# The halo products of a two-branch decoder layer: which operand is stationary

## What was changed

The weights become the stationary side and the two tokens the moving one. For each channel half i the 16 chunks k are accumulated into two columns of b22(q), with the channels on the partitions: 32 matmuls of 128x128 weights and 2 moving columns in place of 16 matmuls of 128x2 weights and 256 moving columns. ScalarE copies the first result (128x4) to XHS, now in STAT; VectorE's product at L759 of the kernel before writes straight into the first two columns of HB[0] and HB[1] through the view HBH. The two turning matmuls, the two copies of ScalarE and the identity go; the fourth product of the second halo's quad and conv1 now wait for VectorE (s_hd).

```diff
--- before.py
+++ after.py
@@ -100,7 +100,7 @@
     w_out_d = nc.dram_tensor("w_out", [4, 128, 8192], F32, kind="ExternalInput").ap()
     wsT_d = nc.dram_tensor("wsT", [128, 8 * 128], F32, kind="ExternalInput").ap()
     bs_t = nc.dram_tensor("bs", [8, 128], F32, kind="ExternalInput")
-    pp_d = nc.dram_tensor("pp", [128, 130], F32, kind="ExternalInput").ap()
+    pp_d = nc.dram_tensor("pp", [128, 128], F32, kind="ExternalInput").ap()
     lng_t = nc.dram_tensor("lng", [1, D], F32, kind="ExternalInput")
     lnb_t = nc.dram_tensor("lnb", [1, D], F32, kind="ExternalInput")
     out_d = nc.dram_tensor("out", [TOK, D], F32, kind="ExternalOutput").ap()
@@ -159,8 +159,7 @@
     SZ = [view(T_O + 30720 + i * 2048, 2048, F32) for i in range(2)]
     HB = [view(T_O + i * 8200, 8200, F32) for i in range(2)]
     TMP = view(T_O + 16400, 4096, F32)
-    XHS = arena[0:2, T_O + 34816:T_O + 35840].bitcast(F32)
-    HHS = arena[0:2, T_O + 35840:T_O + 36864].bitcast(F32)
+    HBH = view(T_O, 16400, F32, "p (c t) -> p c t", c=2)[:, :, 0:2]
     GT = [view(T_O + i * 8192, 8192, F32, "p (s t) -> p s t", s=4) for i in range(2)]
     OG = [[view(T_O + (1 - b) * 16384 + r * 8192, 8192, F32, "p (s t) -> p s t", s=4) for r in range(2)] for b in range(2)]
     MGT = view(T_O + 32768, 4096, BF16, "p (c t f) -> p c t f", c=2, t=2)
@@ -172,9 +171,9 @@
     LNG = view(T_O, 8192, F32)
     LNB = view(T_O + 8192, 8192, F32)
 
-    PP = view(PP_O, 520, F32)
-    ID2 = arena[0:2, PP_O + 512:PP_O + 520].bitcast(F32)
+    PP = view(PP_O, 512, F32)
     STAT = view(ST_O, 2048, F32)
+    XHS = STAT[:, 160:164]
     XHALO = view(XH_O, 64, BF16, "p (k t) -> p k t", k=KC)
 
     S_WSF = view(16384, 4096, F32, "p (h t) -> p h t", h=8)
@@ -317,9 +316,9 @@
                 m.then_inc(s_mp, 1)
 
         def halo_rows(q, w):
-            for k in range(KC):
-                rhs = RAW[w % 3].rearrange("p (j i k c) -> p j k i c", j=2, i=2, k=8)[:, k % 2, k // 2]
-                m = e.matmul(b22(q)[0:2, 0:256].rearrange("p (i c) -> p i c", i=2), XHALO[:, k, :], rhs, start=(k == 0), stop=(k == KC - 1))
+            for i in range(2):
+                for k in range(KC):
+                    m = e.matmul(b22(q)[:, 2 * i:2 * i + 2], plain(w, i, k % 2)[:, k // 2, :], XHALO[:, k, :], start=(k == 0), stop=(k == KC - 1))
             m.then_inc(s_hp, 1)
 
         def quad(q):
@@ -351,11 +350,6 @@
             if ysrc:
                 e.wait_ge(s_yb[s][3], ysrc)
             product(b12(q), plain(w, 0, 0), XR[s][3])
-            if second_halo:
-                e.wait_ge(s_hd, j + 1)
-                for i in range(2):
-                    m = e.matmul(b22(q)[:, 2 * i:2 * i + 2], HHS[:, i * 128:(i + 1) * 128], ID2, start=True, stop=True)
-                m.then_inc(s_hp, 1)
             if q >= 2:
                 e.wait_ge(s_con, 4 * (q - 2) + 4)
             else:
@@ -367,9 +361,9 @@
             if q < 2:
                 e.wait_ge(s_gv, 128) if q == 0 else e.wait_ge(s_mx, 64)
             if first_halo:
-                e.wait_ge(s_ha, 3 * j + 1)
+                e.wait_ge(s_ha, j + 1)
             if second_halo:
-                e.wait_ge(s_ha, 3 * j + 3)
+                e.wait_ge(s_hd, j + 1)
             if ysrc:
                 e.wait_ge(s_yb[s][5], ysrc)
             e.wait_ge(s_ws, 5 * (w - NV) + 3)
@@ -474,9 +468,9 @@
             for tp in range(2):
                 q = q_b(j, 0, tp)
                 if tp == 0:
-                    e.wait_ge(s_hp, 3 * j + 1)
+                    e.wait_ge(s_hp, 2 * j + 1)
                     e.wait_ge(s_hd, j)
-                    e.activation(out=XHS, in_=b22(q)[0:2, 0:256], func=AF.Copy).then_inc(s_ha, 1)
+                    e.activation(out=XHS, in_=b22(q)[:, 0:4], func=AF.Copy).then_inc(s_ha, 1)
                 second(q)
                 for k, (c, t) in enumerate(TILES):
                     tile_done(q, k)
@@ -486,11 +480,7 @@
             for tp in range(2):
                 q = q_b(j, 1, tp)
                 second(q)
-                if tp == 0:
-                    e.wait_ge(s_hp, 3 * j + 3)
-                    for c in range(2):
-                        e.activation(out=HB[c][:, 0:2], in_=b22(q)[:, 2 * c:2 * c + 2], func=AF.Copy).then_inc(s_ha, 1)
-                else:
+                if tp == 1:
                     last_tap(j, 0, 0)
                 last_tap(j, tp, 1)
             second(q_b(j, 2, 0))
@@ -754,9 +744,10 @@
             c11(q)
 
             q, w = q_b(j, 1, 0), w_b(j, 2)
-            e.wait_ge(s_hp, 3 * j + 2)
-            e.wait_ge(s_ha, 3 * j + 1)
-            e.tensor_tensor(out=HHS, in0=XHS, in1=b22(q)[0:2, 0:256], op=ALU.mult).then_inc(s_hd, 1)
+            e.wait_ge(s_hp, 2 * j + 2)
+            e.wait_ge(s_ha, j + 1)
+            e.tensor_tensor(out=HBH, in0=XHS.rearrange("p (c t) -> p c t", c=2),
+                            in1=b22(q)[:, 0:4].rearrange("p (c t) -> p c t", c=2), op=ALU.mult).then_inc(s_hd, 1)
             t32(q)
             t321(q)
             wsum(w, 0)
@@ -1163,7 +1154,7 @@
     w_out0 = f(f(w_out[0]).reshape(16, 128, 4, 512).transpose(2, 1, 0, 3)).reshape(4, 128, 8192)
     wsT = f(np.transpose(np.asarray(w_s[0], np.float32), (2, 0, 1)).reshape(128, 8 * 128))
     bs = f(b_s[0])
-    pp = np.zeros((128, 130), np.float32)
+    pp = np.zeros((128, 128), np.float32)
     pp[:, 0:16] = np.asarray(ln_v_g[0], np.float32).reshape(16, 128).T
     pp[:, 16:32] = np.asarray(ln_v_b[0], np.float32).reshape(16, 128).T
     cw = np.asarray(conv_w[0], np.float32)
@@ -1171,7 +1162,6 @@
         pp[:, 32 + k * 16:48 + k * 16] = cw[k].reshape(16, 128).T
     pp[:, 80:96] = np.asarray(conv_b[0], np.float32).reshape(16, 128).T
     pp[:, 96:128] = np.asarray(b_gate[0], np.float32).reshape(32, 128).T
-    pp[0, 128] = pp[1, 129] = 1.0
     lng = f(np.asarray(ln_g[0], np.float32).reshape(1, D))
     lnb = f(np.asarray(ln_b[0], np.float32).reshape(1, D))
 
```

## The program it belongs to

```python
p = x @ W_in                 # columns [uA | vA | zA | xB | cB | bB | zB | gA | gB]
h = cB * xB
hp = pad(h, 2 tokens ahead)  # causal: tap k reads t-(2-k)
conv = conv_b + conv_w[0]*hp[0:s] + conv_w[1]*hp[1:1+s] + conv_w[2]*hp[2:2+s]
yb = bB * conv * silu(zB)
```

## Baseline

| | us |
|---|---|
| median of 3 runs | 2568.26 |
| lowest, highest | 2563.82, 2940.23 |
| the profiled execution, its own time | 2564.56 |
| its span on core 7 | 2563.0 |
| the spans of the eight cores | 2543.3 to 2563.0 |

### One profiled run, no edit

One profiled execution on the slowest core, in us unless ns is written; L12 is line 12 of the kernel. 1 busy time (PEld: TensorE's weight loads), 2 busy tenths in 40 slices (PEclk: granted clock), 3 DMA queues, 4 the chain that ended last, 5 costly groups with the idle time before them and its releaser, 6 DMA issues.

```text
span 2563.0 us, 38175 instructions; the slowest of 8 cores (2543.3 to 2563.0 us)
## 1 busy us (share of the span) xinstructions
PE 2458.3 (96%) x12580; PEld 1221.6 (48%) x12580; DVE 1680.8 (66%) x2749; ACT 506.4 (20%) x797; POOL 350.8 (14%) x313
## 2 busy tenths in 40 slices
PE   5999899999999999999999999999998986999998
PEld 4788644444444444444444444444443433444443
DVE  2577766766676876767768764444457865884755
ACT  1111133333322121121121222222210000000211
POOL 2111022122100000000000000000002212321432
PEclk9999899999999999999999999999999998999999
DMA  9844544644536454546352244554496696669542
GB/s 146 136 103 101 112 128 116 143 120 111 133 74 124 84 111 98 99 95 128 69 109 58 54 99 128 139 156 133 132 315 227 209 292 227 208 191 317 214 187 93
DMA packets 117262, 366.41 MB, mean 143 GB/s; under 512 B 8528, under 2 KB 61904, under 8 KB 87248
## 3 DMA queue, kind: packets, MB, share of 16 engines
q0 software_dynamic: 34256, 151.01, 29.9%
q1 hardware_dynamic: 78496, 183.07, 21.7%
q10 hardware_dynamic: 4320, 29.89, 3.5%
HBM read 368.13 MB, written 130.02 MB: 194 GB/s over the span
## 4 chain that ended last, share of the span: by engine, by line
PE 79%; DMA 12%; DVE 6%; issue 2%; POOL 1%; DVEq 0%; SPq 0%; ACT 0%; POOLq 0%; ACTq 0%
PE ps L284 69%; PE ps L415 7%; DMA mx_s<-arena 3%; DMA mg_s<-arena 3%; DVE arena L660 2%; DMA arena<-y_s 2%; DMA arena<-xT 2%; DVE arena L671 1%; DMA arena<-wo_s 1%; PE ps L322 1%; DMA arena<-wf_s 1%; DVE arena L562 1%; DVE arena L547 1%; POOL arena L986 1%; DVE arena L612 1%
## 5 line engine op out<-in xcount | busy, mean ns | idle before, releaser
L284 PE MATMUL ps<-arena 128*128 128x512 bf16 x8960 | 1950.3, 380 | 47.9 <-DVE arena L574 39.4
L284 PEld LDWEIGHTS ps<-arena 128*128 128x128 bf16 x8960 | 875.7, 98 | 1113.7 <-issue 72.4
L562 DVE TENSOR_TENSOR arena<-arena 128x1024 bf16<-128x1024 bf16 x480 | 342.9, 757 | 44.4 <-DMA arena<-wo_s 42.6
L301 PE MATMUL ps<-arena 128*128 128x256 bf16 x2048 | 237.4, 280 | 35.1 <-DMA arena<-xT 34.5
L301 PEld LDWEIGHTS ps<-arena 128*128 128x128 bf16 x2048 | 204.7, 100 | 64.9 <-issue 37.1
L415 PE MATMUL ps<-arena 128*128 128x512 bf16 x1024 | 223.0, 381 | 3.7 <-DMA arena<-wf_s 3.7
L425 ACT ACTIVATE arena<-ps 128x512 f32<-128x512 f32 x160 | 95.6, 597 | 629.2 <-PE ps L284 629.1
L912 POOL DMA_DIRECT2D arena<-w_q x64 | 34.8, 544 | 1168.5 <-PE ps L284 1140.7
L574 DVE TENSOR_TENSOR arena<-ps,arena 128x512 f32<-128x512 f32 x160 | 109.5, 684 | 124.0 <-PE ps L284 124.0
L579 DVE TENSOR_TENSOR arena<-arena,ps 128x512 f32<-128x512 f32 x160 | 110.0, 687 | 97.0 <-PE ps L284 85.9
L584 DVE TENSOR_TENSOR ps<-arena,ps 128x512 f32<-128x512 f32 x160 | 111.3, 696 | 83.1 <-PE ps L284 71.6
(11 more groups left out here) (65 smaller groups left out, 1057.6 us busy)
## 6 DMA issues: line engine op xcount, KB each, us to landing
arena<-w_q POOLq DMA_DIRECT2D x64, 1024.0 KB, 9.6
g_s<-arena SPq DMA_DIRECT2D x32, 1024.0 KB, 9.2
arena<-g_s SPq DMA_DIRECT2D x128, 256.0 KB, 5.2
arena<-wo_s POOLq DMA_DIRECT2D x32, 1024.0 KB, 9.0
y_s<-arena SPq DMA_DIRECT2D x32, 896.0 KB, 7.2
arena<-y_s ACTq DMA_DIRECT2D x28, 1024.0 KB, 19.7
mx_s<-arena SPq DMA_DIRECT2D x64, 256.0 KB, 4.3
arena<-mx_s SPq DMA_DIRECT2D x16, 1024.0 KB, 6.2
```

Source lines behind the costliest of these rows:

```text
L284: m = e.matmul(out, lhs[:, k, :], rhs[:, k, :], start=(k == 0 and not more), stop=(k == 7), skip_group_check=more)
L301: m = e.matmul(ps[:, n % 4, 0:256], xk[:, k // 2, c * 128:(c + 1) * 128], wv[:, k, :], start=(k == 0), stop=(k == KC - 1))
L562: e.tensor_tensor(out=SUMF[w % 2][:, k], in0=plainf(w, ai, aj), in1=plainf(w, bi, bj), op=op).then_inc(s_ws, 1)
```

## Timing with the edit

New time over old: 0.9918, so faster.

The median is 2545.9 us of four runs (2542.4 to 2724.4), against 2566.8 us before, now of four runs too. The ratio is 0.9918, with a 95% interval of 0.9895 to 0.994: about 21 us less, between 15 and 27. That is inside the stated range (2544 to 2572 us) and near its low end; the forecast of 2554 us gave the change about half of its effect. One execution of each kernel (2724.4 and 2940.2 us) fell in a slower state of the chip, with a lower granted clock, and is left out of the ratio. The profiled execution took 2547.7 us, its slowest core now core 1.

A forecast was written before the change was run, and what follows sets the result against it. The prediction took TensorE alone to bound the conv stage. From 2564.6 us it took 4.5 us for the turns and 6.4 us for the halo blocks, giving 2554 us, 0.4% less, with a range of 2544 to 2572 us.

The forecast's parts named there:

- What bounds the kernel: Conv stage: TensorE alone sets it, busy 745.00 of 745.00 us; VectorE and ScalarE have spare time.
- The turns: Conv stage, after each second halo block: eight turns of 0.53 us and the cut they make go, 4.5 us saved.
- The price of a pair: Halo blocks: 45 ns per weight load and 2-column matmul, 1.44 us a block instead of 1.84, 6.4 us saved over sixteen.
- the lower end of 31 ns: Halo blocks: lowest price allowed for a pair, with the weight load wholly hidden, 133 - 102 = 31 ns.
- (b): Halo blocks: loads hidden, 31 ns a pair, 0.99 us a block, 2546.5 us in all; chance 0.17.
- (a): Halo blocks: pairs limited like L315's, 56 ns each, 1.79 us a block, 2559 us in all; chance 0.22.
- (c): All sixteen halo blocks: each pair waits out its load, 98 ns, 3.14 us a block, 2581 us, slower; chance 0.12.
- (d): Halo blocks: array near idle, granted clock falls, 2.91 us lost after each block, 2600 us in all; chance 0.04.
- The moved waits: Second halo's fourth product and conv taps wait for VectorE's L759; not felt unless it is over 4 us late.
- The stage's gain: After the conv stage: later loads and transfers hang on TensorE's counts, so the gain is carried to the end whole.

## Afterwards

### Why the prediction came out as it did

What bounds the kernel: right. The stage is TensorE's before and after, and all of the 23.4 us by the chain is TensorE's own time.

The turns: 4.5 us predicted, 5.1 measured by putting them back. I had counted 0.04 of a cut of 0.10 us read before the turn. Nearly all of that 0.10 came from the halo block ahead of it (with the new block the same 16 products take 3.48 us in place of 3.56); the turn's own cut is 0.11 us, and most of it stands behind the turn, where I had not looked.

The price of a pair: here the prediction failed. It took 45 ns, which was the term "31 ns for all the rest of a pass, the bf16 load adds 14". Measured: 24.4. So a block saved 1.06 us where I had 0.40, and sixteen of them 17.0 where I had 6.4: 10.6 of the 12.5 us by which the stage gained more than the sum. Two things in it were wrong. The 133 ns held the start of a four-pass block; the distance of two passes is 111 ns, and 111 - 102 leaves 9 ns, not 31. And the lower end of 31 ns came from that same number, so that even the range of the term did not hold the value. The two terms with 9 ns in place of 31 give 23 ns, close to what was measured, but that is chance: adding and taking off the lengths of records does not give the price of a pair. With 64 weight columns the same working gives 9 + 113 - 84 = 38 ns where 32 was measured, and with 16 columns 9 + 87 - 84 = 12 ns where 25 was. The edges around the halo blocks, 1.4 us in all, were not counted at all.

That the time still fell inside the range is luck in part. 24.4 ns lies below the 38 to 52 ns of the forecast and below the 31 ns of (b), and 2564.6 - 23.4 = 2541.2 us would have been under the range's 2544. It came out inside because the range had scatter added to (b), because the times showed 21 of the 23.4 us, and because the kernel before, with a fourth run, had its median at 2566.8.

The rivals: (a), 56 ns a pair, is out for the reason that stood against it: the 56 ns of L315 were its 128 moving columns, as 29 ns for 64 columns bear out. (b) was nearest, with 2546.5 us, and had too dear a pair all the same, 31 ns; it got 0.17. (c) is out, by the 0.78 us and by the kernel with own columns. The Trainium skill, "TensorE: Matmul & The Clock Gate", section "Back-to-back issue gap", has about 81 ns for a sustained pair with 128 moving columns; L315's pair of that shape took 56 ns, one with 64 moving columns 29 and one with 2 moving columns 25, so here the measurements stand in its place. (d) didn't happen, but blocks of 3.19 us showed the mechanism. Whether a block as long as (c) had it, 3.1 us with fewer pairs, would also set it off, no run shows.

The moved waits cost nothing, as predicted: TensorE is busy throughout the stage, L749 is done half a microsecond after its block and the product that needs it comes five microseconds later. The stage's gain stays whole to the end on the mean of the cores; the slowest core hides 6 to 7 us of that in one profile.

### What to carry to other kernels

Try a product with few tokens with the full 128x128 weights stationary and the few tokens moving: here 32 pairs for two tokens took less than half of the time of 16 matmuls that moved the weights, and the result comes out with the channels on the partitions, so that nothing has to be turned. Keep the shape at all 128 weight columns, and keep such blocks short between dense products; 1.58 us was short enough here, 3.19 us was not. When a unit price is read from a short piece of the chain, take the distance between the instructions, not the piece divided by their number.

### What the runs showed of the hardware

A pair of a 128x128 bf16 load and a matmul with 2 moving columns took 24.4 to 25 ns for 32, 64 and 128 pairs in a row; with 64 moving columns 29 ns; with 16 weight columns 25 ns as well, with 64 weight columns 32 ns, dearer than with 128. Where all loads have 128 weight columns the profile shows no idle loader around the halo blocks; with 2, 16 or 64 columns it shows 0.42 us before each, and the chain is about 0.08 us longer behind it. Matmuls adding to the same two columns every 25 ns did not slow. During or right after blocks of 3.19 us of such pairs the granted clock sometimes fell to 0.50 for 3.4 or 6.8 us though the profile shows no idle TensorE; with blocks of 1.58 us it did not. At a mean clock of 0.58 the pairs still took 25 ns.
